# A hybrid decoder step: another order of projection slots, turns and value products in the folded banded attention, with a table load and a weight rounding moved on ScalarE

## The diff under test

On TensorE the third query slot follows the second at once, then come the turns of all four quarters, the first gate slot, all value products, and the other two gate slots. Before, the first two turns stood ahead of the third query slot, and the first gate slot parted the value products. On ScalarE the load of the exponential's table moves behind the first score copies of a pair. The rounding of the gate block's weights moves from the end of the previous pair to a place before the last quarter of exponentials.

```diff
@@ ScalarE, before the pairs
             for g in range(SLOTS):
                 sig(here, "sigz", 3 * (QZ + 1) + g + 1, g, zb)
-            split_hi(qz(3))
@@ ScalarE, a pair
             def pair(m):
                 B, now = Blocks(QZ, 2, m), pair_of(m)
                 last = is_last(m)
-                nc.scalar.preload_act_table_set("natural_log_exp_and_others")
...
                 previous(0)
                 previous(1)
+                nc.scalar.preload_act_table_set("natural_log_exp_and_others")
                 exponentials_of(0)
                 previous(2)
                 exponentials_of(1)
                 previous(3)
                 exponentials_of(2)
+                split_hi(B(3))
                 exponentials_of(3)
...
                     for g in range(SLOTS):
                         sig(now, "sigz", B(3)[0] * 3 + (g + 1), g, zb)
-                    split_hi(B(5))
@@ TensorE, a pair
-                t.wait_ge(dve_done, dve.at(now, "f1_3"))
-                t.wait_ge(dve_done, dve.at(now, "t15"))
-                turned(0)
-                turned(1)
                 next_slot(2)
-                turned(2)
-                turned(3)
-                for n in range(4):
-                    values(n)
+                t.wait_ge(dve_done, dve.at(now, "f1_2"))
+                for j in quarters:
+                    turned(j)
                 gate_slot(0)
-                for n in range(4, NC):
+                for n in range(NC):
                     values(n)
                 gate_slot(1)
                 gate_slot(2)
```

## The program it belongs to

```python
def swa_prompt(q, k, v, sinks):          # 16 query heads, 2 key heads, head width 64, window 128
    qb = q.reshape(B, nb, WINDOW, B_KVHEADS, B_GROUP, B_HDIM)      # nb = 8 blocks of 128 queries
    kk = jnp.concatenate([prev(kb), kb], axis=2)                   # previous and own block of keys
    vv = jnp.concatenate([prev(vb), vb], axis=2)
    s = jnp.einsum('bnqhgd,bnshd->bnhgqs', qb, kk).astype(jnp.float32) * scale
    s = s - alibi_slopes(B_QHEADS).reshape(B_KVHEADS, B_GROUP, 1, 1) * dist
    s = jnp.where(valid[None, :, None, None], s, NEG)              # 128 keys of the 256 are in the band
    p = sink_softmax(s, sinks)
    o = jnp.einsum('bnhgqs,bnshd->bnqhgd', p, vv.astype(jnp.float32)).reshape(B, T, B_QW)
...
    hb = ob * jax.nn.silu(zb.astype(jnp.float32))                  # decoder_layer: the gate z
```

## The kernel as it stood

| what | value |
|---|---|
| median of three runs | 1286.15 us (1283.98 to 1286.58) |
| the profiled execution, its own time | 1287.34 us |
| its span in the trace | 1285.5 us |
| PE (TensorE matmul) busy | 1249.7 us, 97% of the span |
| PEld (TensorE weight load, beside the matmuls) busy | 1194.2 us, 93% |
| DVE (VectorE) busy | 598.2 us, 47% |
| ACT (ScalarE) busy | 504.6 us, 39% |
| POOL (GpSimd) busy | 258.3 us, 20% |
| mean granted TensorE clock | 0.995 of full speed |

### Its profile

The page is one execution under the profiler, slowest core; times in us unless marked ns, Lnnn a source line. Parts: engine busy times, 40 slices in busy tenths (PEclk is TensorE's granted clock), DMA queues, the critical chain, the costliest instruction groups (busy, mean ns, idle before and its releaser), DMA issues.

```text
span 1285.5 us, 22948 instructions
## 1 busy us (share of the span) xinstructions
PE 1249.7 (97%) x9068; PEld 1194.2 (93%) x9068; DVE 598.2 (47%) x1225; ACT 504.6 (39%) x1049; POOL 258.3 (20%) x119
## 2 busy tenths in 40 slices
PE   6999999999999999999999999999999999999998
PEld 5999999999999999899999999898888899999885
DVE  6666758574756764400000255566665103335222
ACT  6554553535363543511111344544555214113111
POOL 1221213222231312122221211101110122332000
PEclk9999999999999999999999999999999899999999
DMA  6213020212212130211113310111101112331331
GB/s 203 70 36 83 20 82 22 78 49 67 67 33 67 35 82 19 66 49 49 36 46 73 87 31 19 33 33 33 33 17 45 50 49 51 84 79 50 114 119 37
DMA packets 137281, 73.72 MB, mean 57 GB/s; under 512 B 37585, under 2 KB 133666, under 8 KB 137218
## 3 DMA queue, kind: packets, MB, share of 16 engines
q1 hardware_dynamic: 137234, 73.08, 20.6%
HBM read 63.85 MB, written 10.22 MB: 58 GB/s over the span
## 4 chain that ended last, share of the span: by engine, by line
PE 51%; DVE 6%; ACT 2%; issue 1%; ACTq 0%; DVEq 0%
PE pj L1010 35%; PE pj L1026 4%; PE pj L1380 3%; DVE scores L1691 2%; DVE scores L1701 2%; PE ps_a L1380 1%; PE ps_e L1380 1%; PE ps_a L1261 1%; PE ps_e L1261 1%; PE ps_c L1380 1%; PE ps_d L1380 1%; PE ps_b L1380 1%; DVE scores L1679 1%; ACT L864 1%; DVE stat L1669 0%
## 5 line engine op out<-in xcount | busy, mean ns | idle before, releaser
L1010 PE MATMUL pj<-xn_h,w_h 128*128 128x352 f32 x1656 | 542.9, 328 | 1.3 <-ACT sgb L916 1.3
L1010 PE MATMUL pj<-xn_h,w_l 128*128 128x352 f32 x1656 | 533.0, 322 | 0.0
L1010 PE MATMUL pj<-xn_l,w_h 128*128 128x352 f32 x1656 | 532.1, 321 | 0.0
L587 POOL TENSOR_TENSOR w_l<-w_raw,w_h 128x1024 fp32r<-128x1024 f32 x82 | 200.6, 2446 | 774.0 <-ACT w_h L659 750.4
L1010 PEld LDWEIGHTS pj<-xn_h,w_h 128*128 128x128 f32 x1656 | 311.4, 188 | 10.2 <-issue 2.9
L1010 PEld LDWEIGHTS pj<-xn_l,w_h 128*128 128x128 f32 x1656 | 312.4, 189 | 0.3
L1010 PEld LDWEIGHTS pj<-xn_h,w_l 128*128 128x128 f32 x1656 | 311.6, 188 | 0.0
L659 ACT ACTIVATE w_h<-w_raw 128x1024 fp32r<-128x1024 f32 x80 | 84.3, 1054 | 115.8 <-PE pj L1010 99.8
L1633 DVE TENSOR_TENSOR mg<-sg,pj 128x352 f32 (+1 forms) x24 | 12.4, 521 | 153.2 <-PE pj L1010 150.4
L1010 PE MATMUL pj<-hl_l,w_h 128*128 128x352 f32 x168 | 54.2, 323 | 0.0
L1010 PE MATMUL pj<-hl_h,w_l 128*128 128x352 f32 x168 | 54.2, 323 | 0.0
(11 more groups left out here) (412 smaller groups left out, 2096.7 us busy)
## 6 DMA issues: line engine op xcount, KB each, us to landing
w_raw<-in_w_in_dram SPq DMA_DIRECT2D x132, 256.0 KB, 3.5
x_t<-in_x_prompt_dram SPq DMA_DIRECT2D x8, 512.0 KB, 8.3
s<-in_state_hgrn_dram SPq DMA_DIRECT2D x8, 512.0 KB, 4.2
out_dram<-s SPq DMA_DIRECT2D x8, 512.0 KB, 3.2
w_raw<-in_w_pa_dram SPq DMA_DIRECT2D x16, 256.0 KB, 3.0
w_raw<-in_w_pb_dram SPq DMA_DIRECT2D x16, 256.0 KB, 5.1
wo_raw<-in_w_out_dram SPq DMA_DIRECT2D x8, 512.0 KB, 3.7
x_o<-in_x_prompt_dram SPq DMA_DIRECT2D x8, 512.0 KB, 4.7
```

The costliest lines, as they stand in the source:

```text
L587: g.tensor_tensor(w_l[p][:], w_raw[p][:], w_h[p][:].bitcast(F32), ALU.subtract).then_inc(w_lo_ready, 1)
L1010: mm = nc.tensor.matmul(pj[g][:, 0:W], w[:, kt, :], x[:, kt, span(g)], start=(kt == 0 and m == 0), stop=(kt == KT - 1 and m == 2))
```

## Timing with the edit

Change in run time: -0.8%.

The changed kernel takes 1276.91 us (median of six runs, 1274.26 to 1278.68) against 1286.37 us for the kernel before (six runs). The ratio is 0.992, with a 95% interval of 0.9903 to 0.9936: about 9.5 us faster.

The account below looks back on a forecast made before the run. TensorE was taken to bound the attention. Its wait falling (9.5 us) and one switch less a pair (about 1 us) sum to 10.5 us; 1286.15 less this gives 1275.6 us, between 1272.5 and 1279.5 us.

Parts of the forecast that it names:

- the old wait: TensorE ahead of the first turn: 1.19 us a pair for the last quarter's bias and maximum, asked before any turn.
- The step that failed: Fourth turn on TensorE: last division ends near 814.5 us, turn not due before 815.2 us, so no wait.
- GpSimd's subtraction beside the divisions: GpSimd and VectorE hold each other up, over 1.4 us waits every pair, about 1288 us; chance of slower 0.04.
- The hole: TensorE's wait ahead of the first turn, filled by the third query slot: 1.19 us a pair, 9.5 us over eight.
- The switch between slots and attention work: TensorE: one switch less in each pair, estimated at 0.1 to 0.2 us a pair, about 1 us in all.
- ScalarE's earlier start: Score copies ahead of the table load: folds start some 2 us sooner, only about 0.6 us reaching the last quarter.

## Looking back

### Why the prediction was right in its sum, and where its terms were off

**The main cause is TensorE's new order.** Before the change TensorE waited 1.19 us in each of eight pairs ahead of the first turn, for the maximum of the last quarter. The prediction said that the third query slot, which needs nothing of the softmax, would carry TensorE past that wait. With this order alone, ScalarE untouched and the old wait kept, the kernel took 1273.22 us against 1287.01 us; a pair fell from 34.14 to 32.39 us, and TensorE was busy in all of its 32.39 us. These 13.8 us are more than the whole measured gain of 9.5 us; in the changed kernel, which has the same order, a pair took 32.73 us.

**The step that failed** is the one that kept the fourth turn free of waits: on the clock of a pair that starts at 798.26 us, the prediction had the last division end near 814.5 us, and the fourth turn not due before 815.2 us. Put on that clock, the division ended at 815.2 us and the turn was due at 815.0 us. (The times that follow are those of the changed kernel's trace, in which the pair starts 0.97 us earlier.) The prediction named GpSimd's subtraction beside the divisions, but only as the way to a slower kernel, at over 1.4 us a pair; in the sum it stood at nothing. It does happen, and costs about 0.3 us. The rounding, moved ahead of the last exponentials, starts the subtraction at 810.29 us; the division of the third quarter starts at 810.31 us and takes 2.92 us instead of 0.69 us; the last division queues behind it, and the fourth turn waits until 814.30 us instead of starting at 814.06 us. With the rounding put back alone no division was stretched, a pair took 32.39 us and the kernel 1273.08 us. With the table load put back alone the stretched division and the 32.73 us stayed (1277.39 us). The Trainium skill (SBUF — State Buffer, section Who interferes with whom) states that a VectorE instruction with two inputs in SBUF contends with a GpSimd instruction that reads SBUF, that the ports which the two engines share are an exclusive lock, and that the order of issue decides who blocks. The trace agrees: the division reads scores and reciprocals, both in SBUF, starts 0.02 us behind the subtraction, and ends 0.54 us after it, about what is left of its own 0.69 us.

**The terms that were mis-sized** are two, both too small. The hole was priced at its wait, 1.19 us, but filling it was worth more: with only the old wait weakened, the third query slot started 1.40 us earlier in the pair (12.42 us after the pair's start, against 13.82 us), because a first turn that had waited also took 0.65 us and not 0.44 us. The switch between slots and attention work was estimated at 0.1 to 0.2 us a pair. With the value products put together, and nothing else changed, a pair was 0.34 us shorter. The two sum to 1.74 us, and with the new order alone a pair lost 1.75 us; so that the two query slots now run as one piece adds nothing that can be seen.

The errors have opposite signs. The prediction expected about 1.3 us a pair: some 0.4 us too little for the hole and the switch, and about 0.3 us for the stretched division left out. The measured gain of a pair was 1.41 us (34.14 less 32.73; 1.43 us on the mean of seven pairs). The last pair, which the prediction counted like the others, was even longer than before: it has no gate slots, so its value products stand straight behind the turns and wait for the unfolding. From its first score to the first turn of the cached keys it took 27.40 us before and 27.89 us changed. The whole stage between these two marks took 266.3 us before (730.0 to 996.3) and 256.8 us changed (731.9 to 988.7), 9.5 us less: some 10.0 us from seven pairs, less 0.5 us. That 1275.6 us met 1276.91 us so closely is in part luck, since these errors partly cancelled.

**ScalarE's earlier start gave nothing.** The prediction gave it 0.6 us for the last quarter, not on the path once the slot fills the hole. That was right. Alone, with the old order, it cut the wait ahead of the first turn from 1.19 to 0.65 us, and the kernel took 1287.96 against 1287.01 us (ratio 0.9995 to 1.003), because the stretched division cost 0.44 us at the first value products. Under the new order, the kernel with the moved table load and without the moved rounding took 1273.08 us, and the one with neither 1273.22 us.

**The old wait was stronger than the turns needed,** which the prediction saw and put no price on. With only this wait weakened the kernel took 1280.98 us and a pair 33.40 us: the hole went, and about half of its 1.40 us was lost again ahead of the value products, whose first unfoldings stand behind the last division. The order is what keeps work over these waits: a slot ahead of the turns, and a slot between the turns and the value products.

### What to carry to other kernels

Where an engine that bounds the time waits for a chain on others, put its independent work between the two, and look also at what the next consumer of that chain will wait for: weakening the wait alone won about half of the hole here, the order all of it. A move on an engine off the path moves what it releases, too: the rounding was harmless, but it started GpSimd's subtraction beside a division with two operands in SBUF. A change of several parts that meets its forecast may still hold a part that costs; only runs of the parts show it.

### What the runs showed of the hardware

Whether VectorE is held up beside GpSimd's subtraction depends on the VectorE instruction, not on GpSimd being busy as such. Beside a subtraction of 2.4 us, the division stretched from 0.69 to 2.92 us and, with the rounding put back at the end of the previous pair, one bias-and-maximum instruction on two SBUF tiles from 0.29 to 1.39 us, while the two ahead of it, which read a score bank in PSUM and the bias, kept 0.28 and 0.29 us:

```profile
832.73 2.39 POOL L587 TENSOR_TENSOR w_l<-w_raw,w_h 128x1024 fp32r<-128x1024 f32 x1 [14.44 <-ACT w_h L659]
...
833.46 0.29 DVE L1686 CUSTOM_DVE_ANT_0 scores<-ps_a,bias 128x128 f32<-128x128 f32 x1
...
833.89 1.39 DVE L1686 CUSTOM_DVE_ANT_0 scores<-scores,bias 128x128 f32<-128x128 f32 x1
```

There it cost nothing: the pair kept its 32.39 us, with TensorE busy throughout. In the kernel before, the copy of 32 columns behind the unfolding, with one input, took 1.09 to 1.13 us in the seven pairs where a subtraction ran beside it; it took 0.17 us in the last pair and in the changed kernel, where none did.

The table load took 1.28 us, and the next activation started 0.01 us after its end (801.10 us, from 799.81 us).
